# First taps and squares on ScalarE, and the long convolution's taps two at a time in four key and value units

## The edit

- ScalarE does tap 0 of the long convolution (weight as scale, bias as bias) for one block after each gate of za, and the last one before the q units. VectorE did it behind each gated product.
- ScalarE does tap 0 of the short convolution for one block behind each zb unit. VectorE did it at the head of `conv_b`.
- ScalarE squares the deviations of the channel norm. VectorE did it behind the subtraction of the mean.
- VectorE does two taps at k1, k3, v1 and v3, none at zg0 and zg5, one at all others, so that none are left over after zg7.
- In the dense layer VectorE counts a semaphore up three times for each hidden block but the first.

```diff
@@ -73,6 +73,7 @@
 ATTEND = [("ob", 0), ("g", 2, 0), ("g", 2, 1), ("ot", 0), ("g", 2, 2), ("g", 2, 3), ("ob", 1), ("g", 2, 4),
           ("mean", 0), ("g", 2, 5), ("ot", 1), ("g", 2, 6), ("g", 2, 7), ("var", 0)]
 MEAN_AFTER = 4
+TAPS_AT = {("k", 1): 2, ("k", 3): 2, ("v", 1): 2, ("v", 3): 2, ("zg", 0): 0, ("zg", 5): 0}
 TAIL, HEAD = T, T + NSAMP
 LAST = 3
 SCORES = [0, 1, 2, 3, 8, 4, 5, 6, 7, 9]
@@ -515,7 +516,7 @@
         lg_zero, pos_read = sem("lg_zero"), sem("pos_read")
         glu_done = sem("glu_done")
         conv_b_done = sem("conv_b_done")
-        conv_a_tap = sem("conv_a_tap")
+        conv_a_tap, conv_a_first, conv_b_first = sem("conv_a_tap"), sem("conv_a_first"), sem("conv_b_first")
         negmax = sem("negmax")
         probs = sem("probs")
         dev_ready = sem("dev_ready")
@@ -945,6 +946,23 @@
                 act.copy(hidden[:, f, TAIL:HEAD], dh[:, f % 2, SEQ:T]).then_inc(dhh_ready, 1)
 
             for l in range(DEPTH):
+                def first_tap_a(j):
+
+                    act.wait_ge(glu_done, 2 * (JA * l + j + 1))
+                    w, b = col(l, "w_conv_a", K_A * j), col(l, "b_conv_a", j)
+                    act.activation(ca[:, j, 0:SEQ], ua[:, j, 0:SEQ], ACT.Identity, scale=w, bias=b)\
+                       .then_inc(conv_a_first, 1)
+                    act.activation(samp(ca[:, j, SEQ:T]), seg_a(j, 0, DSEQ), ACT.Identity, scale=w, bias=b)\
+                       .then_inc(conv_a_first, 1)
+
+                def first_tap_b(j):
+
+                    emptied(act, l, "zb", j)
+                    w, b = col(l, "w_conv_b", K_B * j), col(l, "b_conv_b", j)
+                    act.activation(cb[:, j, 0:SEQ], zb[:, j, 0:SEQ], ACT.Identity, scale=w, bias=b)\
+                       .then_inc(conv_b_first, 1)
+                    act.activation(samp(cb[:, j, SEQ:T]), seg_b(j, 0, DSEQ), ACT.Identity, scale=w, bias=b)\
+                       .then_inc(conv_b_first, 1)
 
                 for n in range(JA):
                     if n == 3:
@@ -956,8 +974,11 @@
                     made(l, "za", 2 * n + 1)
                     frees(act.activation(sg[:, n], bank(l, "za", 2 * n + 1)[:, 0:T], ACT.Sigmoid,
                                          bias=col(l, "b_in", ZA_G + n)), l, "za", 2 * n + 1)
+                    if n:
+                        first_tap_a(n - 1)
 
                 split_for(tile_of(l, "q", 0).done)
+                first_tap_a(JA - 1)
                 act.wait_ge(hist_ready, HIST * l + 1 + JB + 2)
                 for n in range(JC):
                     made(l, "q", n)
@@ -985,8 +1006,11 @@
                     b = col(l, "b_in", ZB + n)
                     ident_bias(zb[:, n, K_B - 1:K_B - 1 + SEQ], bank(l, "zb", n)[:, 0:SEQ], b)
                     frees(ident_bias(seg_b(n, K_B - 1, DSEQ), samp(bank(l, "zb", n)[:, SEQ:T]), b), l, "zb", n)
+                    if n:
+                        first_tap_b(n - 1)
 
                 act.wait_ge(hist_ready, HIST * (l + 1))
+                first_tap_b(JB - 1)
                 for n in range(JB):
                     if n == 0:
                         split_for(tile_of(l, "zg", 0).done)
@@ -1022,6 +1046,8 @@
                     elif key[0] == "g":
                         gates_of(2, key[2], None)
 
+                emptied(act, l, "mean", 0)
+                act.activation(sg[:], ca[:], ACT.Square).then_inc(dev_ready, 1)
                 made(l, "var", 0)
                 frees(act.activation(dev, bank(l, "var", 0)[:, 0:T], ACT.Sqrt, scale=1.0 / D_A,
                                      bias=eps_c[:, 0:1]), l, "var", 0)
@@ -1042,7 +1068,7 @@
                     made(l, "rg", n)
                     frees(act.activation(rr[:, n], bank(l, "rg", n)[:, 0:T], ACT.Sigmoid,
                                          bias=col(l, "b_rg_a", n)), l, "rg", n)
-                act.wait_ge(conv_a_tap, K_A * (l + 1))
+                act.wait_ge(conv_a_tap, (K_A - 1) * (l + 1))
                 act.wait_ge(tails_ready, 2 * (JA + JB) * (l + 1))
                 for n in range(JB):
                     made(l, "rg", JB + n)
@@ -1328,17 +1354,13 @@
             for l in range(DEPTH):
                 def conv_b(j0):
 
-                    for j in (j0, j0 + 1):
-                        emptied(dve, l, "zb", j)
-                    for k in range(K_B):
+                    dve.wait_ge(conv_b_first, 2 * (JB * l + j0 + 2))
+                    for k in range(1, K_B):
                         for j in (j0, j0 + 1):
                             w = col(l, "w_conv_b", K_B * j + k)
                             for out, in_ in ((cb[:, j, 0:SEQ], zb[:, j, k:k + SEQ]),
                                              (samp(cb[:, j, SEQ:T]), seg_b(j, k, DSEQ))):
-                                if k == 0:
-                                    ins = dve.tensor_scalar(out, in_, w, col(l, "b_conv_b", j), ALU.mult, ALU.add)
-                                else:
-                                    ins = mac(out, in_, w, out)
+                                ins = mac(out, in_, w, out)
                         if k < K_B - 1:
                             link(ins)
                         else:
@@ -1362,20 +1384,19 @@
                     z = bank(l, "za", 2 * j)
                     dve.scalar_tensor_tensor(out=ua[:, j, K_A - 1:K_A - 1 + SEQ], in0=z[:, 0:SEQ], scalar=b,
                                              in1=sg[:, j, 0:SEQ], op0=ALU.add, op1=ALU.mult).then_inc(glu_done, 1)
-                    dve.wait_ge(glu_done, 2 * (JA * l + j) + 1)
                     dve.scalar_tensor_tensor(out=seg_a(j, K_A - 1, DSEQ), in0=samp(z[:, SEQ:T]), scalar=b,
                                              in1=samp(sg[:, j, SEQ:T]), op0=ALU.add, op1=ALU.mult)\
                        .then_inc(glu_done, 1)
                     dve.wait_ge(glu_done, 2 * (JA * l + j + 1))
-                    frees(dve.tensor_scalar(ca[:, j, 0:SEQ], ua[:, j, 0:SEQ], col(l, "w_conv_a", K_A * j),
-                                            col(l, "b_conv_a", j), ALU.mult, ALU.add), l, "za", 2 * j)
-                    ins = dve.tensor_scalar(samp(ca[:, j, SEQ:T]), seg_a(j, 0, DSEQ), col(l, "w_conv_a", K_A * j),
-                                            col(l, "b_conv_a", j), ALU.mult, ALU.add)
-                ins.then_inc(conv_a_tap, 1)
+                    dve.wait_ge(glu_done, 2 * (JA * l + j + 1))
+                    dve.sem_inc(evac[plan.tiles[l, "za", 2 * j].bank], 1)
                 def tap(k):
 
-                    dve.wait_ge(conv_a_tap, K_A * l + k)
+                    if k > 1:
+                        dve.wait_ge(conv_a_tap, (K_A - 1) * l + k - 1)
                     for j in range(JA):
+                        if k == 1:
+                            dve.wait_ge(conv_a_first, 2 * (JA * l + j + 1))
                         w = col(l, "w_conv_a", K_A * j + k)
                         mac(ca[:, j, 0:SEQ], ua[:, j, k:k + SEQ], w, ca[:, j, 0:SEQ])
                         ins = mac(samp(ca[:, j, SEQ:T]), seg_a(j, k, DSEQ), w, samp(ca[:, j, SEQ:T]))
@@ -1409,9 +1430,9 @@
                         largest(n)
                     if key == (l, "zg", 5):
                         probabilities()
-                    tap(taps.pop(0))
-                for k in taps:
-                    tap(k)
+                    for _ in range(TAPS_AT.get(key[1:], 1)):
+                        tap(taps.pop(0))
+                assert not taps
                 def samples_lo(q):
 
                     dve.wait_ge(oh_ready, (H_C + 2) * l + H_C + q + 1)
@@ -1426,10 +1447,8 @@
                         conv_b({0: 0, 1: 2, 2: 4, 6: 6}[n])
                     if n == MEAN_AFTER + 1:
                         filled(dve, l, "mean", 0)
-                        dve.wait_ge(conv_a_tap, K_A * (l + 1))
+                        dve.wait_ge(conv_a_tap, (K_A - 1) * (l + 1))
                         frees(mac(ca[:], over(bank(l, "mean", 0)[:, 0:T], JA), -1.0 / D_A, ca[:]), l, "mean", 0)
-                        emptied(dve, l, "mean", 0)
-                        dve.tensor_tensor(sg[:], ca[:], ca[:], ALU.mult).then_inc(dev_ready, 1)
 
                 for n in range(H_C):
                     dve.wait_ge(oh_ready, (H_C + 2) * l + n + 1)
@@ -1567,6 +1586,8 @@
                         emptied(dve, l, "u", f)
                         if f:
                             hidden_lo(f - 1)
+                            for _ in range(3):
+                                dve.sem_inc(dve_placed, 1)
                     hidden_lo(FT - 1)
                     split_for(last_rows(l, "down", FT))
                     residual(2 * l + 1, l, "down")
@@ -1931,7 +1952,7 @@
                     elif key[0] == "g":
                         blocks((l, *key), xTh, xTl, T)
                     elif key[0] == "mean":
-                        pe.wait_ge(conv_a_tap, K_A * (l + 1))
+                        pe.wait_ge(conv_a_tap, (K_A - 1) * (l + 1))
                         take(pe, l, "mean", 0)
```

## The computation

```python
z = x @ w_in + b_in
z_a, z_b, z_g, q, z_m = jnp.split(z, SPLITS, axis=-1)
u = z_a[..., :D_A] * jax.nn.sigmoid(z_a[..., D_A:])            # D_A = 512
u_full = jnp.concatenate([buf_a, u], axis=1)
c_a = causal_depthwise_conv(u_full, w_conv_a, b_conv_a)         # 31 taps
y_a = jax.nn.silu(layer_norm(c_a, ln_a_g, ln_a_b)) @ w_a_out    # norm over the 512 channels
xb_full = jnp.concatenate([buf_b, z_b], axis=1)
c_b = causal_depthwise_conv(xb_full, w_conv_b, b_conv_b)        # D_B = 1024, 4 taps
h_seq, h_last = rg_lru(c_b, h0, w_a, b_a, w_x, b_x, lam)
y_b = (h_seq * jax.nn.gelu(z_g)) @ w_b_out
# cross-attention of q into 256 keys and values (y_c), gates, merge, w_mix_out;
# then a dense SwiGLU (layer 0) or 8 experts, two per token (layer 1)
```

## Baseline

| | |
|---|---|
| median of three executions | 1917.83 us (1915.32 to 1918.96) |
| the profiled execution, its own time / its span | 1920.39 us / 1918.6 us |
| TensorE busy, share of the span | 1806.6 us, 94% |
| VectorE busy | 1454.7 us, 76% |
| ScalarE busy | 1050.2 us, 55% |
| mean granted clock of TensorE | 0.978 |
| 576 multiply-adds of 128 x 256 or 128 x 64 of the taps (L1192) | 180.0 us, 383 ns each |

### Profiler output for the unedited kernel

One profiled execution on the slowest core, in us unless ns is written; L12 is line 12 of the kernel. 1 busy time (PEld: TensorE's weight loads), 2 busy tenths in 40 slices (PEclk: granted clock), 3 DMA queues, 4 the chain that ended last, 5 costly groups with the idle time before them and its releaser, 6 DMA issues.

```text
span 1918.6 us, 30252 instructions
## 1 busy us (share of the span) xinstructions
PE 1806.6 (94%) x11495; PEld 1564.9 (82%) x11496; DVE 1454.7 (76%) x2067; ACT 1050.2 (55%) x1191; POOL 132.1 (7%) x159
## 2 busy tenths in 40 slices
PE   7998999899999999899979999999999999999993
PEld 7887899799987989789957777878787888888782
DVE  6998686665535899868576667888888888886766
ACT  4453654534334535374354566677777676765553
POOL 1110000000000111000012001020202020100000
PEclk9999999999999999999989999999999999999997
DMA  7564344344443554534336669999999999996763
GB/s 265 201 227 180 110 143 145 111 175 154 144 143 114 192 202 167 188 134 142 132 137 254 270 250 390 360 354 357 348 355 351 362 347 376 331 384 218 277 241 90
DMA packets 119393, 447.10 MB, mean 233 GB/s; under 512 B 11056, under 2 KB 11184, under 8 KB 118784
## 3 DMA queue, kind: packets, MB, share of 16 engines
q1 hardware_dynamic: 112288, 424.45, 59.9%
q0 software_dynamic: 7008, 21.34, 3.5%
HBM read 435.68 MB, written 12.67 MB: 234 GB/s over the span
## 4 chain that ended last, share of the span: by engine, by line
PE 39%; issue 4%; DVE 3%; ACT 2%; DMA 2%; SPq 0%; POOLq 0%; DVEq 0%; ACTq 0%; POOL 0%
PE psum L2053 11%; PE psum L2054 11%; PE psum L2055 11%; PE psum L2077 2%; ACT wph L639 2%; DMA e_ring<-experts 1%; DVE wpl L645 1%; PE psum L1767 1%; PE psum L2109 1%; PE psum L2118 1%; DVE hT L1711 0%; DMA out_acc<-arena,rows_out 0%; DVE stats L1201 0%; DVE arena L1704 0%; DMA x<-out_acc 0%
## 5 line engine op out<-in xcount | busy, mean ns | idle before, releaser
L645 DVE TENSOR_TENSOR wpl<-e_ring,wph 128x2048 fp32r<-128x2048 f32 x269 | 607.3, 2291 | 95.0 <-ACT wph L639 93.8
L639 ACT CAST wph<-e_ring 128x2048 fp32r<-128x2048 f32 x269 | 502.3, 1904 | 136.9 <-DMA e_ring<-experts 68.9
L589 DVE TENSOR_TENSOR wl<-ring,wh 128x1024 fp32r<-128x1024 f32 x234 | 285.3, 1224 | 202.6 <-ACT wh L583 201.8
L1781 PE MATMUL psum<-xTh,wh 128*128 128x320 f32 x1184 | 377.4, 319 | 38.7 <-DVE wl L589 22.8
L1782 PE MATMUL psum<-xTl,wh 128*128 128x320 f32 x1184 | 371.8, 314 | 0.0
L1783 PE MATMUL psum<-xTh,wl 128*128 128x320 f32 x1184 | 371.6, 314 | 0.0
L583 ACT CAST wh<-ring 128x1024 fp32r<-128x1024 f32 x234 | 243.5, 1046 | 156.6 <-PE psum L1802 71.2
L2053 PE MATMUL psum<-wph,xe 128*128 128x512 f32 (+1 forms) x768 | 296.3, 386 | 9.2 <-issue 5.3
L2054 PE MATMUL psum<-wph,xe 128*128 128x512 f32 (+1 forms) x768 | 291.0, 379 | 0.0
L2055 PE MATMUL psum<-wpl,xe 128*128 128x512 f32 (+1 forms) x768 | 289.6, 377 | 0.0
L1781 PEld LDWEIGHTS psum<-xTh,wh 128*128 128x128 f32 x1184 | 227.8, 192 | 51.5 <-DVE wl L589 32.1
(11 more groups left out here) (323 smaller groups left out, 2260.9 us busy)
## 6 DMA issues: line engine op xcount, KB each, us to landing
e_ring<-experts SPq DMA_DIRECT2D x264, 1024.0 KB, 6.0
ring<-stream SPq DMA_DIRECT2D x274, 512.0 KB, 3.2
lnp<-rows POOLq DMA_DIRECT2D x4, 1024.0 KB, 6.0
x<-x POOLq DMA_DIRECT2D x3, 512.0 KB, 5.6
arena<-x0T SPq DMA_DIRECT2D x2, 640.0 KB, 5.9
o_a<-arena POOLq DMA_DIRECT2D x2, 540.0 KB, 8.1
o_k<-arena POOLq DMA_DIRECT2D x2, 512.0 KB, 6.4
o_v<-arena POOLq DMA_DIRECT2D x2, 512.0 KB, 8.4
```

The lines of the kernel that those rows point to most:

```text
L589: dve.tensor_tensor(wl[:, q % SPLITS, :], ring[:, u % SLOTS, :], wh[:, q % SPLITS, :].bitcast(F32), ALU.subtract).then_inc(lo_done, 1)
L639: act.copy(wph[:, SLOT_OF[m % NPOS], :], ring_place(m).rearrange("p u c -> p (u c)")).then_inc(hi_e, 1)
L645: dve.tensor_tensor(wpl[:, s, :], ring_place(m).rearrange("p u c -> p (u c)"), wph[:, s, :].bitcast(F32), ALU.subtract).then_inc(lo_e, 1)
L1781: pe.matmul(out, h[:, k], hi[:, k], start=(k == 0), stop=False)
```

## Expected

TensorE was taken to bound the mixing half, standing only where VectorE is late with low parts or ring slots. Per layer 11.5 us regained less 8 lost gives 3.5, 7 us in all: 1911 us, range 1901 to 1922.

## On the chip

Change in run time: +1.2%.

The changed kernel takes 1939.57 us (median, 1937.59 to 1940.55), the kernel before 1917.71 us beside it: ratio 1.0115, 95% interval 1.0103 to 1.0128. It is 21.9 us slower, where 7 us less had been forecast. The two executions whose traces are read here took 1937.59 and 1920.39 us, 17.2 us apart.

What follows compares the result with a forecast made beforehand.

Steps and rivals of the forecast that it cites:

- the price of the placement: Key and value units: VectorE's lead used up, four added taps of 2.45 us delay TensorE; 9.8 us a layer, taken as 8.
- The sum: Mixing half of both layers: 11.5 us regained less 8 lost, 3.5 us a layer, 7 us faster in all.
- strongest way to the other side: New key and value stands lower TensorE's clock, loads keep a third of later waiting; about 1923 us, slower given 0.16.
- nearly all of it back: Behind the gate units: TensorE's stands and lost clock, at most some 11.5 us a layer, nearly all regained as VectorE's work leaves.
- the short convolution: Behind the gate units: each pair gives up 1.18 us of first taps on VectorE, four pairs a layer 4.7 us.
- ScalarE's new work falls into its waits: Both layers' mixing half: ScalarE's added work, about 10 us a layer, fits into its waits for TensorE.
- the squares: Channel norm, after the gate units: the squares leave VectorE too, part of what goes; no size of their own.

## Review

### Why the prediction was wrong

**The main cause.** The kernel became 21.9 us slower because VectorE does two taps at four of the key and value units, where it had no lead left. With that placement alone, on the kernel before, it took 1939.41 us against 1918.38; with the placement alone undone, the changed kernel took 1917.79 us. ScalarE's new work is not the cause: its two parts, measured below, cost 4.8 us and gained 5.4.

**Nearly right, in part by luck: the price of the placement.** The prediction held that VectorE's lead is used up in the key units (2.72 us a unit for TensorE, 3.5 us for VectorE), so that each added tap of 2.45 us delays TensorE by nearly as much: four taps are 9.8 us, and it took 8 us a layer, with some slack that later load waits would hold. Alone, the placement lengthened the stage from the last gate of za to the last gelu (zg7) by 10.1 and 10.0 us. But only part of that is stands: over the whole stage TensorE's idle time grew from 4.2 to 11.1 us in layer 0 and from 4.0 to 9.8 us in layer 1, by 6.9 and 5.8 us. Its granted clock there fell from 1.00 to 0.97 and 0.96, over 116 us an estimated 3.5 and 4.6 us more. The sum had the clock at nothing, so that its 8 us came as near as they did is in part luck. In the changed kernel the stretch from 56 to 122 us has 6.9 us more of stands (10.1 against 3.2), and a granted clock of 0.94 instead of 1.00 over 60 us is worth an estimated 3.6 us.

That the new stands would lower the clock, and that loads would keep a part of the later waiting, was the prediction's own strongest way to the other side, and both came. It put that part at a third and the time at about 1923 us.

**Wrong, and the step that failed: "nearly all of it back", 11.5 us a layer behind zg.** The prediction took TensorE's stands and lost clock there as VectorE's, and the three taps leaving a piece of 12.41 us, with the first taps and the squares, as the cure. The changed kernel regained 0.8 and 1.6 us. With those three taps simply left out of the kernel before, and nothing added elsewhere, the stage from zg7 to the root of the variance changed by -0.7 and +0.3 us; with the taps only moved, and all else as before, by -0.7 and +0.6 us. So the piece was worth nothing there. Of the 8.2 us of stands in layer 0, 1.30 us named ScalarE's copies of the attention's probabilities as what came last, and not VectorE. The stand at the first g2 unit named VectorE as its last releaser, which was true, but VectorE's own next wait was one step behind: for a high part, that for a load, and the load for a ring slot. The prediction, and the description of the kernel before, let a slot come free only with a weight's low part. The units of cached keys and values have no low part: in the code the load waits until TensorE's products with them are done (`elif u >= SLOTS: sp.wait_ge(mm_done, plan.unit_done[u - SLOTS])`). The load queue's waits for these products from 140 to 210 us (total us, times, longest), before and then after, and behind them the high part of the changed kernel that waits for the load:

```profile
SPq L700 <- PE psum L1767: 20.5, 2, 13.2
```

```profile
SPq L701 <- PE psum L1788: 18.8, 2, 13.3
```

```profile
172.80 1.05 ACT L584 CAST wh<-ring 128x1024 fp32r<-128x1024 f32 x1 [7.83 <-DMA ring<-stream]
```

With the three taps left out the longest of them is 12.7 us and the high part waits 7.39 us, before 13.2 and 7.76. So VectorE, 7.4 us earlier, waited 7.03 us instead of 0.67 for the next high part. The three pairs of the short convolution, 5.07 us each, come behind it and ended as late as before: 30.2 us after zg7 in layer 0, before 30.5. TensorE's two stands in layer 0 went from 2.96 and 3.94 us to 0.56 and 5.75 us: the wait moved.

That these pairs hold the second stand is shown by the kernel before with the third of them moved two units of g2 later: that stand fell from 3.94 to 0.96 us and the stage became 5.3 and 2.5 us shorter. The kernel did not gain by it (1921.11 us against 1918.53): another stand, for the low parts of the attention, grew from 1.37 to 4.30 us, and the stage behind the root by 5.0 and 3.8 us.

The Trainium skill, "Perfetto Trace Analysis", section Optimization Strategy, says to find the gaps on the engine in question, see which semaphore blocks them and what updates it, and then make that dependency start sooner or finish faster. This case's trace agrees, with one step more: the update's own wait, 7.03 us here, has to be followed too.

**Right in part: the short convolution.** Its first taps do lie behind that load, 1.18 us a pair, 3.5 us for the three pairs ahead of the second stand. With the first taps alone on ScalarE the stage behind zg7 was 4.1 and 3.3 us shorter than before, and the kernel took 1912.99 us against 1918.38, ratio 0.9975.

**Nearly right: ScalarE's new work falls into its waits.** One stand of TensorE, ahead of the first unit of zg, grew with it: 0.88 us before (at 121.33 us) and 0.87 with the taps moved alone, but 1.69 us in the changed kernel and in both runs that keep the first taps on ScalarE.

**Missed: the squares.** The prediction counted them as relief for VectorE. In ScalarE's fixed order they stand behind the last g2 gate, so in the changed kernel they ended 48.6 us after zg7, where VectorE had ended them after 43.9, and TensorE stood 1.77 us ahead of the product that sums them. With the taps put back and the squares on ScalarE the kernel took 1917.79 us, with the squares back on VectorE too 1912.99: 4.8 us lost, and with them nearly the whole gain of the first taps.

**The sum, per layer.** Predicted: 8 lost, 11.5 regained, 3.5 faster. Measured in the stages: 11.2 and 11.0 lost, 0.8 and 1.6 regained. The three parts measured by runs are +21.8 us for the taps' places (1939.57 less 1917.79), +4.8 us for the squares, and -5.4 us for the first taps with the counting of the semaphore in the dense layer, together +21.2, as they must be, since each run differs from the next by one part. The counting alone was not run; from the merge of layer 0 to the last gate of za in layer 1, which holds the dense layer, the traces show 346.4 us before and 346.3 after.

Not tried: the ring slots of the cached values freed earlier.

### What to carry to other kernels

Work for an engine with a static stream belongs where that engine has a lead, and the lead is read by comparing its time a unit with the bound engine's, stretch by stretch: a tap of 2.45 us in units of 2.72 us that already had 3.5 us of VectorE work cost about its full length, in stands and in lost clock together. Before counting on a wait, follow its releaser one step further; here that engine waited next for a load which waited for the bound engine, and taking 7.4 us of work from it only lengthened its own wait. When work moves to another engine, look at what stands ahead of it in that engine's order, not only at whether the engine is idle.

### What the runs showed of the hardware

A first tap took longer on ScalarE: 0.59 to 0.60 us for 128 x 256 and 0.43 to 0.44 us for 128 x 64, against 0.41 and 0.31 us on VectorE. The Trainium skill, "ScalarE: Activation LUTs", section What ACT_TABLE_LOAD costs, gives 186 ns plus 0.833 ns a column and about 93 ns for each scale or bias read from memory, which makes an estimate of 585 ns for 256 columns with both; the trace has 593 to 600.

In the changed kernel, with four stands of TensorE of 1.7 to 3.0 us from 70 to 100 us, the granted clock was 0.88 in 70 to 84 us and 0.89 in 84 to 100 us. In the kernel before, with stands of under 0.7 us, it was 1.00. The products behind one stand of 3.3 us in the changed kernel (at 189 us) ran 0.27 us apart for the next 3.5 us, where they are otherwise 0.147 us apart.
